# A transformer layer on eight cores: finer input loads, squares summed on TensorE, constant products ahead of the first data

**Profiler page.** One profiled execution on the slowest core, in us unless ns is written; L12 is line 12 of the kernel. 1 busy time (PEld: TensorE's weight loads), 2 busy tenths in 40 slices (PEclk: granted clock), 3 DMA queues, 4 the chain that ended last, 5 costly groups with the idle time before them and its releaser, 6 DMA issues.

```text
span 398.9 us, 5818 instructions; the slowest of 8 cores (383.1 to 398.9 us)
## 1 busy us (share of the span) xinstructions
PE 348.5 (87%) x2321; PEld 298.7 (75%) x2321; DVE 254.3 (64%) x505; ACT 100.8 (25%) x170; POOL 135.0 (34%) x126
## 2 busy tenths in 40 slices
PE   0789999999849899979978999999999999985582
PEld 0468888989849757745645799999999999963361
DVE  0875988994999965792579111112653645799956
ACT  3861061125002363230312221000100002336701
POOL 0723110058888999440043000000000004665900
PEclk9979999999987767855885888888899999998987
DMA  8994454896749703300310125997779988898000
GB/s 208 345 307 138 159 212 173 143 264 199 237 116 297 273 2 105 105 2 0 105 53 2 54 58 161 308 328 246 231 260 285 317 290 306 275 305 276 0 0 27
DMA packets 23934, 71.51 MB, mean 179 GB/s; under 512 B 6411, under 2 KB 6795, under 8 KB 23779
## 3 DMA queue, kind: packets, MB, share of 16 engines
q1 hardware_dynamic: 18432, 66.33, 51.9%
q10 hardware_dynamic: 5475, 4.81, 4.9%
HBM read 69.82 MB, written 1.31 MB: 178 GB/s over the span
## 4 chain that ended last, share of the span: by engine, by line
PE 58%; DVE 19%; POOL 14%; DMA 3%; ACT 3%; issue 2%; ACTq 0%; DVEq 0%; POOLq 0%
PE bank L1000 23%; PE bank L730 11%; POOL otab L390 4%; POOL tmpp L390 4%; PE bank L702 4%; PE bank L703 3%; PE bank L704 3%; DVE wr L358 3%; PE bank L921 3%; PE bank L913 2%; PE bank L1029 2%; DVE hl L1084 2%; POOL wr L358 2%; DMA late<-in_late 2%; PE bank L750 2%
## 5 line engine op out<-in xcount | busy, mean ns | idle before, releaser
L1000 PE MATMUL bank<-h,w 128*128 128x128 f32 x704 | 82.8, 283 | 0.3 <-DVE h L1491 0.3
L1000 PEld LDWEIGHTS bank<-h,w 128*128 128x128 f32 x704 | 82.3, 199 | 0.5 <-DVE h L1491 0.5
L358 POOL TENSOR_TENSOR wr<-w,dh 128x1024 fp32r<-128x1024 f32 x12 | 32.8, 2760 | 133.0 <-ACT dh L681 133.0
L730 PEld LDWEIGHTS bank<-hn,w 128*128 128x128 f32 x320 | 42.7, 214 | 1.6 <-issue 0.7
L730 PE MATMUL bank<-hn,w 128*128 128x128 f32 x320 | 43.3, 298 | 0.0
L702 PE MATMUL bank<-hh,wh 128*128 128x512 f32 x64 | 28.6, 446 | 14.3 <-DVE wl L1077 12.3
L1029 PE MATMUL bank<-dh,ggs 128*128 128x512 f32 x44 | 20.2, 459 | 11.0 <-DVE wr L358 8.3
L702 PEld LDWEIGHTS bank<-hh,wh 128*128 128x128 f32 x64 | 13.3, 208 | 19.0 <-DVE wl L1077 12.3
L703 PE MATMUL bank<-hl,wh 128*128 128x512 f32 x64 | 27.1, 423 | 0.0
L704 PE MATMUL bank<-hh,wl 128*128 128x512 f32 x64 | 26.9, 420 | 0.0
L913 PE MATMUL bank<-diag,prob 88*128 88x88 f32 x96 | 17.4, 347 | 6.6 <-DVE diag L1430 6.6
(11 more groups left out here) (273 smaller groups left out, 656.2 us busy)
## 6 DMA issues: line engine op xcount, KB each, us to landing
w<-in_wst SPq DMA_DIRECT2D x122, 512.0 KB, 5.7
x<-in_xT SPq DMA_DIRECT2D x4, 512.0 KB, 10.2
pre<-in_pre ACTq DMA_DIRECT2D x1, 1546.0 KB, 13.9
u_scr<-uraw ACTq DMA_DIRECT2D x4, 256.0 KB, 2.4
uin<-u_scr ACTq DMA_DIRECT2D x8, 110.0 KB, 7.8
mask<-in_mask ACTq DMA_DIRECT2D x1, 528.0 KB
cst<-in_cst ACTq DMA_DIRECT2D x1, 359.5 KB, 7.8
rt<-in_pos ACTq DMA_DIRECT2D x1, 256.0 KB, 17.3
```

The costliest lines, as they stand in the source:

```text
L358: N.tensor_tensor(rests[s][:], slots[s][:].rearrange("p a b -> p (a b)"), dh[:, k % DRING].bitcast(F32), ALU.subtract).then_inc(ready, 1)
L730: ins = M.matmul(out, w[:, first + k], x_[:, step * k + at:step * k + at + P], start=(k == 0), stop=(k == n - 1))
L1000: ins = M.matmul(out, w[:, k], x_[:, NQ * k:NQ * k + P], start=(k == 0), stop=(k == KT - 1))
```

**Timings so far.**

- time, median of 3: 387.07 us (386.75 to 401.12)
- span of the profiled execution, slowest core: 398.9 us
- span of core 2 in it: 383.1 us, mean granted clock 0.910
- PE busy, slowest core: 348.5 us (87%)
- DVE busy: 254.3 us (64%)
- ACT busy: 100.8 us (25%)
- POOL busy: 135.0 us (34%)
- DMA: 71.51 MB, mean 179 GB/s

**Task.**

```
h = rmsnorm(x, norm_mix[l])
proj = h @ w_in[l]
q, kc, vc, ksl, vsl, kwn, vwn, ng, u, ga, gb = jnp.split(proj, IN_OFFSETS, axis=-1)
...
y_a = nsa_attention(q, k_cmp, v_cmp, k_slc, ...)
y_b = s5_layer(u, ...)
merged = jax.nn.sigmoid(ga) * (y_a @ w_proj_a[l]) + jax.nn.sigmoid(gb) * (y_b @ w_proj_b[l])
x = x + merged @ w_out[l]
h2 = rmsnorm(x, norm_ffn[l])
```

**Patch.** The input comes in 8 transfers of one block each, and the first weights behind the first of them. The norm weights of this norm (gmix, 8 columns) are loaded alone; the other 192 columns of their tensor follow later. ScalarE rounds the first weights after block 0. The ring of squares has 4 places; GpSimd adds nothing, and TensorE multiplies each block's squares by ones (4 products of 2 columns for each block), adding up in one bank, between the products of U0. Before all that it multiplies ones by ones 20 times into a bank that is used later.

```diff
+WARM = 20
+SQS = 4
-        sq = at("sq", [P, 2, T], F32, V2)
+        sq = at("sq", [P, SQS, T], F32, V2)
...
-            for i in range(4):
-                sp.dma_start(x32[:, 2 * i:2 * i + 2, :], xT[:, 2 * i:2 * i + 2, :]).then_inc(x_in[i], 16)
-                if i == 0:
+            for k in range(KT):
+                sp.dma_start(x32[:, k], xT[:, k]).then_inc(x_in[k], 16)
+                if k == 0:
                     load(0)
...
-            for k in range(1, KT - 1):
-                g.wait_ge(sq_ok, k + 1)
-                if k > 1:
-                    g.wait_ge(sq_used, k - 1)
-                ins = N.tensor_tensor(acc[:], sq[:, 0] if k == 1 else acc[:], sq[:, k % 2], ALU.add)
-                ins.then_inc(sq_used if k < KT - 2 else acc_ok, 1)
...
-            a.dma_start(late[:], late_d).then_inc(late_in, 16)
+            a.dma_start(lt("gmix"), late_d[:, LATE["gmix"][0]:LATE["gmix"][1]]).then_inc(gmix_in, 16)
...
-            a.wait_ge(late_in, 16)
+            a.wait_ge(gmix_in, 16)
             for k in range(KT):
-                if k % 2 == 0:
-                    a.wait_ge(x_in[k // 2], 16)
+                a.wait_ge(x_in[k], 16)
                 A.activation(hh[:, k], x32[:, k], ACT.Copy, scale=lt("gmix")[:, k:k + 1]).then_inc(hh_ok, 1)
-                if k == 1:
+                if k >= SQS:
+                    a.wait_ge(sq_used, k - SQS + 1)
+                A.activation(sq[:, k % SQS], x32[:, k], ACT.Square).then_inc(sq_ok, 1)
+                if k == 0:
                     hi(0)
-                if k >= 2:
-                    a.wait_ge(sq_used, max(1, k - 2))
-                A.activation(sq[:, k % 2], x32[:, k], ACT.Square).then_inc(sq_ok, 1)
                 if k == 3:
+                    a.dma_start(late[:, LATE["gffn"][0]:], late_d[:, LATE["gffn"][0]:]).then_inc(late_in, 16)
                     a.dma_start(cst[:], cst_d).then_inc(cst_in, 16)
...
+            def squares(k):
+
+                pe.wait_ge(sq_ok, k + 1)
+                for t in range(NQT):
+                    ins = M.matmul(psum(4)[:, 2 * t:2 * t + 2], sq[:, k % SQS, P * t:P * t + P], ones[:, 0:2],
+                                   start=(k == 0 and t == 0), stop=(k == KT - 1), skip_group_check=True)
+                ins.then_inc(sq_used if k < KT - 1 else ss_ok, 1)
+
             def feature(name):
...
+                if n == 0:
+                    squares(0)
                 pe.wait_ge(w_lo, WIDE_AT[name] + 1)
...
                     if n == 0:
                         pe.wait_ge(hl_ok, k + 1)
+                        if k < KT - 1:
+                            squares(k + 1)
...
+            pe.wait_ge(ones_ok, 1)
+            for _ in range(WARM):
+                M.matmul(psum(7)[:, 0:P], ones[:], ones[:], start=True, stop=True)
             feature("U0")
-
-            pe.wait_ge(ones_ok, 1)
-            pe.wait_ge(acc_ok, 1)
-            pe.wait_ge(sq_ok, KT)
-            for t in range(NQT):
-                tok = slice(P * t, P * t + P)
-                M.matmul(psum(4)[:, 2 * t:2 * t + 2], acc[:, tok], ones[:, 0:2], start=True, stop=False)
-                ins = M.matmul(psum(4)[:, 2 * t:2 * t + 2], sq[:, (KT - 1) % 2, tok], ones[:, 0:2],
-                               start=False, stop=True)
-            ins.then_inc(ss_ok, 1)
             feature("U1")
...
-            v.wait_ge(late_in, 16)
+            v.wait_ge(gmix_in, 16)
             for k in range(KT):
                 v.wait_ge(hh_ok, k + 1)
...
-                if k == 1:
+                if k == 0:
                     lo(0)
```

More of the change, by code:

```diff
@@ L301, in build @@
             free[s] = max(n - 1, 1) if name in WIDE_AT else n + 1
-        x_in = [sem(f"x_in{i}") for i in range(4)]
+        x_in = [sem(f"x_in{k}") for k in range(KT)]
+        gmix_in = sem("gmix_in")
         pre_in, cst_in, late_in, pos_in, mask_in = (sem(n) for n in ("pre_in", "cst_in", "late_in", "pos_in", "mask_in"))
@@ L312, in build @@
         ones_ok, zero_ok = sem("ones_ok"), sem("zero_ok")
-        hh_ok, hl_ok, sq_ok, sq_used, acc_ok, xown_ok = (sem(n) for n in ("hh_ok", "hl_ok", "sq_ok", "sq_used", "acc_ok", "xown_ok"))
+        hh_ok, hl_ok, sq_ok, sq_used, xown_ok = (sem(n) for n in ("hh_ok", "hl_ok", "sq_ok", "sq_used", "xown_ok"))
         ss_ok, var_ok, sd_ok, rs_ok, hn_ok = (sem(n) for n in ("ss_ok", "var_ok", "sd_ok", "rs_ok", "hn_ok"))
@@ L1490, in _ @@
                 tt(x1[:, blk], xown[:, blk], quarters(3 + h), ALU.add)
+                if h == 0:
+                    v.wait_ge(late_in, 16)
                 V.tensor_tensor(rows(h2, KT)[:, blk], x1[:, blk], lt("gffn")[:, blk].unsqueeze(2).to_broadcast([P, 4, NQ]),
```

**Outcome.** The edit cost 2.1% of the run time.

The changed kernel takes 396.34 us (median of 4 runs, 393.77 to 396.76) against 387.05 us (median of 4, 386.75 to 401.12) for the kernel before. Some executions have one die, or both, at a lower granted clock and take some per cent longer; the ratio of those without is 1.0214, 95% interval 1.0159 to 1.0270. The profiled execution spans 387.5 us (core 5) to 395.0 us (core 7).

The account below looks back on a forecast made before the run. TensorE was taken to set the pace, in the first feature (5.4 + 6.65 = 12.05 us) and, without a gap, behind it. The second feature starts 4.0 us earlier, nearly all kept: 387.07 - 3.8 = 383.3 us, range 379.8 to 386.8.

Parts of the forecast that it names:

- The step that failed: First feature: constant products leave TensorE at 0.40 us instead of 0.63 per 512 columns; with 28 interleaved sum products, 12.05 us.
- A second term: Start of the first feature: first wide product at 9.2 us instead of 12.38, with four sum products ahead of it.
- The rival named: After 100 us: early TensorE activity raises the throttle, 3% more clock from some 250 us, about 391 us; slower by over 2%: 0.03.
- What was right: First 25 us: remainders fall from 1.60 to about 0.75 us without GpSimd adds; ScalarE needs about 17 us.
- A second miss: Behind the second feature: TensorE busy without a gap, so nearly all of the 4.0 us shift reaches the end, less some tenths.

**Why the prediction was wrong.**

**The main cause of the slowdown.** Between the wide products of the first feature the change puts 24 sum products whose moving operand has 2 columns (8 more stand ahead of them). With them there, TensorE is granted 1.2 GHz instead of 2.4 from about 12 to about 32 us on all 8 cores (granted clock 0.50 to 0.54), although the profile calls it busy for all of that time. A product of 512 columns takes 0.63 us instead of 0.39, the second feature starts at 32.1 us instead of 24.7, and the products behind it at 38.7 us instead of 30.6 (means of 8 cores). That lag of 8 us stays 8.0 at the first gate block and 6.5 near 80 us; the whole kernel is 9.3 us slower. With the same sum products widened to 128 columns of ones, and nothing else changed, that stretch was granted 2.4 GHz (1.00 on seven cores, 0.93 on one; a product of 512 columns at 0.39 us on the core shown) and the products behind the second feature started at 27.9 us. In the kernel before, with the sums moved to TensorE (and four places for the squares) and nothing else changed, 2 columns made it 1.7% slower than before and 128 columns 0.5%, on one chip.

**The step that failed.** The prediction held that the constant products would leave TensorE at its faster rate "from the start", and so priced every sum product at 0.24 us and the first feature with its sums at 12.05 us. On the core shown they took 19.4 us (10.37 to 29.76), four sum products 1.70 us instead of 0.95, and the second feature started at 29.8 us instead of 21.3. The price was taken from eight sum products standing together at 2.4 GHz. At that clock it holds: with 128 columns, at the faster rate throughout, the first feature with its 24 sum products took 10.7 us (10.54 to 21.26). It is the rate that was lost, with 24 sum products of 2 columns mixed in.

**A second term was off.** The first wide product was put at 9.2 us, with four sum products ahead of it. The kernel has eight ahead (so 24 between, and not 28), and the second four wait for the squares of the second block. The first wide product started at 11.8 us in the mean of 8 cores, no earlier than before (11.7), though rounding started 2.2 us earlier (5.3 against 7.5). With the sums put back on GpSimd, the finer loads and the constant products kept, it started at 9.2 us.

**The constant products gave nothing.** They did bring TensorE to 2.4 GHz: with the sums back on GpSimd the first wide product took 0.50 us on all eight cores. In the changed kernel it took 0.48 us on three cores; on the other five the rate had fallen again in waits of 2.0 to 3.0 us ahead of it. On the three it fell within 1.2 us of the first wide product. With sum products of 128 columns in the same place the clock fell near 12 us too, but on five of sixteen cores, and was back by 16 us. Without the constant products the changed kernel started the products behind the second feature at 38.4 us, as late as with them (38.7). The Trainium skill, page "TensorE: Matmul & The Clock Gate", section "Part 1: The HAM clock gate", says that the lower clock is the default state and that activity releases it. The traces agree: the first wide products took 0.77 and 0.63 us without the constant products, and 0.48 and 0.39 us behind them on the core shown. To be called busy by the profile is not enough, as the stretch with PE at 20.00 of 20.00 us and a clock of 0.51 shows.

**The rival named had the wrong place and mechanism.** It was that more early activity would lower the clock past 100 us, for 391 us. From 100 to 380 us the changed kernel was granted 0.90 to 0.91, no less than any core of the kernel before (0.81 to 0.90). The clock was lost at once, and the run with more work in each sum product had more clock in the first 32 us, not less.

**What was right.** The remainders on VectorE fell from 1.60 us to between 0.70 and 0.75 with GpSimd idle; with the adds put back on GpSimd they were at 1.60 again. ScalarE was not what held TensorE: on the core shown it had its last square done at 17.9 us, and it had been put at about 17 us.

**A second miss, hidden by the first.** The prediction held that nearly all of a head start of 4 us would reach the end. With the sums at 128 columns there was a head start, 2.7 us at the products behind the second feature against the kernel before, and the time was 0.2% below the kernel before on one chip and 0.1% above on another. The chain of waits leads through the weights. The slot for the fifth wide feature's weights came free at 23.85 us instead of 29.08, yet ScalarE got them at 37.48 instead of 35.97, and VectorE's long chain behind them (angles and tables) started at 39.80 instead of 38.29. At the first gate block TensorE waited 2.32 us for an operand that VectorE took behind the fourth feature's weights, which had landed at 30.12 us. Near 75 us it waited 3.11 us for a remainder behind the long chain, and came back at half the clock. A PE that is 15.00 of 15.00 us busy from 45 to 60 us was read as the bound; the chain of waits of the kernel before already ran through the weights' DMA (6.87 us from 29.08) and VectorE. That the transfers are the bound is read from these chains; no run moved them.

**Left open.** By what property of the 2-column products the clock stays down was not separated further: only 2 and 128 columns were run. Why the lag near 80 us (6.5 us) ends as 4 us on one core (387.5 us) and nearly 12 on another (395.0), against the 383.1 of the kernel before, was not isolated. Three cores of the changed kernel waited once more from 80 to 100 us and were granted 0.83 to 0.91 of the clock there. The 20 constant products alone, on the kernel before, were not run.

**What to carry to other kernels.**

Products with very few moving columns, mixed into a stream of wide ones, can cost the wide ones half their rate: take the clock of the stretch from the durations of a known product, and widen the narrow ones (a time of 1.05 us for four of 128 columns against 0.95 for four of 2 columns, both at 2.4 GHz, is next to nothing). A head start at the beginning can be gone at the next wait that it does not move: see in the chain of waits which one ends next, and whether it is a transfer on a DMA that is already full. Constant products ahead of the data paid nothing here, since what followed, waits of 2 to 3 us or products of 2 columns, lost the clock again. And compare means over the cores: the one core shown before and the one after differ by 2.0 us at the first wide product, the means by 0.1.

**What was unexpected in the hardware.**

- TensorE without a gap and yet at 1.2 GHz for 20 us: four 2-column sum products took 1.70 us there, and 0.95 us at 2.4 GHz on the same core at 7 us.
- The granted clock of the records can read 1.00 where the rate is the lower one: in the kernel before with the 2-column sums, core 2 has 1.00 from 12 to 32 us, though its products of 512 columns take the same 0.63 us there as in the changed kernel, where the record says 0.51. In the row the clock is the third number from the end:

```profile
12.00:32.00 20.00, 20.00 (x71) 17.81 (x72) 6.47 (x16) 8.88 (x14) 0.00 (x0) 1.00 0.97 310
```

  The Trainium skill, page "TensorE: Matmul & The Clock Gate", section "Seeing it yourself", warns of this: "Don't fully trust per-event HAM data". The two runs agree with it; the durations decide.
- GpSimd adding 128x512 float32 blocks beside VectorE stretched a remainder, which takes 0.70 to 0.75 us alone, to 1.60 us.
